# Scale and shift applied to x itself, and conditioning sums contracted on TensorE

## What was changed

- Once SC1 and SH1 are known for a block of 128 features, VectorE multiplies and adds them onto x (turned, in xraw), in halves of 512 tokens; the split into high and low comes after that. The key weights are split like all others, and there is no key bias. h_own is copied out of xt by ScalarE.
- SC1 and SH1 (mod1), GT1 and SC2 are contracted over features by TensorE. The stationary operand is the conditioning vector's 128 values, each repeated over 32 columns, so that one matmul writes 32 PSUM partitions; four of them, each into its own 32 partitions (a column group), take four different panels (mod1) or four quarters of a row (GT1, SC2). ScalarE copies the mod1 rows to SBUF and TensorE adds them up into columns with a vector of zeros and four ones.
- The stream has the GT1 and SC2 panels right after the key weights, ahead of all query weights (before, two query units came ahead of them), and two mod1 units instead of four ahead of x.
- The order of the key sets and their PSUM banks change, as do the waits that guard them.

```diff
...
+LATE_MODS = [("mod", m, k) for m in (GT1, SC2) for k in range(KT)]
+STREAM += LATE_MODS
+STREAM += [("w", w) for w in range(W_Q, W_V)]
...
-            def sum_mod1(kt):
-                for k in range(1, KT):
-                    pool.wait_ge(mod1_scaled, KT * MOD1_POOL.index(kt) + k + 1)
-                    if k > 1:
-                        pool.wait_ge(*mod1_done(kt, k - 1))
-                    pool.tensor_tensor(mod1_row(kt), mod1_row(kt), mod1_panel(kt, k), ALU.add).then_inc(mod1_added[1], 1)
             for i in range(TT):
                 token_scale(i)
-            for kt in MOD1_POOL:
-                sum_mod1(kt)
             for n in range(2 * HEADS):
-                if n == 4:
-                    for k in range(1, KT):
-                        pool.wait_ge(sc2_scaled, k + 1)
-                        if k > 1:
-                            pool.wait_ge(sc2_added, k - 1)
-                        pool.tensor_tensor(sc2_sum[:, :], sc2_sum[:, :], staged_unit(POS["mod", SC2, k]), ALU.add).then_inc(sc2_added, 1)
...
-                elif unit[1] < W_Q:
-                    u = unit[1] % KEY_UNITS
-                    act.wait_ge(mods1_done, u + 1 if unit[1] < W_K23 else KEY_UNITS)
-                    for i in range(2):
-                        last = act.activation(split_part(s, 0)[:, half(i)], staged_unit(p)[:, half(i)], ACT.Copy,
-                                              scale=gains[:, 0, 2 * u + i:2 * u + i + 1])
-                    last.then_inc(hi_made, 1)
...
-            def mod1_scale(kt, first=0, end=KT):
-                for k in range(first, end):
-                    if k % 4 == 0:
-                        act.wait_ge(*arrived(POS["mod1", kt, k // 4]))
-                    act.activation(mod1_panel(kt, k) if k else mod1_row(kt), mod1_panel(kt, k), ACT.Copy, scale=cond[:, k:k + 1])\
-                        .then_inc(mod1_scaled, 1)
...
+            def read_x(i):
+                act.wait_ge(xt_turned, 2 * i + 1)
+                act.activation(xraw[:, 0:4, chunk(i)], four(bank[XT_BANKS[2 * i]][:, :]), ACT.Copy).then_inc(xt_raw[0], 1)
+            def read_mod1(kt):
+                act.wait_ge(mod1_acc, 2 * kt + 2)
+                act.activation(mod1_rows[:, kt, :], mod1_sum(kt), ACT.Copy).then_inc(mod1_read, 1)
+            def h_high(kt, part):
+                act.wait_ge(h_made, h_count(kt, part))
+                act.activation(xt[:, 0, kt, half(part)], xraw[:, kt, half(part)], ACT.Copy).then_inc(h_hi, 1)
...
+            act.wait_ge(h_lo, h_count(KT - 1, 0))
+            for x in range(2):
+                last = act.activation(h_own[:, x, :, :], xt[:, x, :, chunk(0)].bitcast(F32), ACT.Copy)
+            last.then_inc(h_own_done, 1)
+            weights_hi(W_K23 + 2, 2)
             weights_hi(W_Q, 2)
-            for k in range(KT):
-                panel = staged_unit(POS["mod", SC2, k])
-                act.wait_ge(*arrived(POS["mod", SC2, k]))
-                if k == 0:
-                    act.wait_ge(h_own_done, 1)
-                act.activation(panel if k else sc2_sum[:, :], panel, ACT.Copy, scale=cond[:, k:k + 1]).then_inc(sc2_scaled, 1)
...
+            for k in range(KT):
+                last = v.tensor_scalar(cond_cols[:, k, :], ones[:, 0:QUAD], cond[:, k:k + 1], None, ALU.mult)
+            last.then_inc(cond_cols_done, 1)
+            for g in range(GROUPS):
+                last = v.tensor_scalar(quad_rows[:, g, :], ones[:, :], ident[:, g * QUAD:g * QUAD + 1], None, ALU.mult)
+            last.then_inc(quads_done, 1)
+            def read_x(i):
+                dve.wait_ge(xt_turned, 2 * i + 2)
+                v.tensor_scalar(xraw[:, 4:8, chunk(i)], four(bank[XT_BANKS[2 * i + 1]][:, :]), 1.0, None, ALU.mult).then_inc(xt_raw[1], 1)
+            def make_h(kt, part):
+                dve.wait_ge(xt_raw[kt // 4], 4 * part + 4)
+                dve.wait_ge(mods1_done, kt + 1)
+                x = xraw[:, kt, half(part)]
+                v.tensor_scalar(x, x, gains[:, 0, kt:kt + 1], shifts[:, 0, kt:kt + 1], ALU.mult, ALU.add).then_inc(h_made, 1)
...
+            def h_low(kt, part):
+                dve.wait_ge(h_hi, h_count(kt, part))
+                low(xt[:, 1, kt, half(part)], xraw[:, kt, half(part)], xt[:, 0, kt, half(part)]).then_inc(h_lo, 1)
...
-            def sum_mod1(kt, ks):
-                for k in ks:
-                    if k % 4 == 0:
-                        dve.wait_ge(*arrived(POS["mod1", kt, k // 4]))
-                    if k == 0:
-                        dve.wait_ge(cond_done, 1)
-                        v.tensor_scalar(mod1_row(kt), mod1_panel(kt, 0), cond[:, 0:1], None, ALU.mult).then_inc(mod1_added[0], 1)
-                    else:
-                        dve.wait_ge(*mod1_done(kt, k - 1))
-                        v.scalar_tensor_tensor(mod1_row(kt), mod1_panel(kt, k), cond[:, k:k + 1], mod1_row(kt), ALU.mult, ALU.add)\
-                            .then_inc(mod1_added[0], 1)
-            def add_key_bias(unit):
-                pair, u = divmod(unit, KEY_UNITS)
-                into = key_bias_rows[pair]
-                dve.wait_ge(*arrived(POS["w", unit]))
-                for i in range(2):
-                    kt = 2 * u + i
-                    w = staged_unit(POS["w", unit])[:, half(i)]
-                    if kt == 0:
-                        v.tensor_scalar(into, w, shifts[:, 0, 0:1], None, ALU.mult).then_inc(key_bias_added, 1)
-                    else:
-                        dve.wait_ge(key_bias_added, KT * pair + kt)
-                        v.scalar_tensor_tensor(into, w, shifts[:, 0, kt:kt + 1], into, ALU.mult, ALU.add).then_inc(key_bias_added, 1)
...
+                sums = mod1_sum(kt)
+                v.scalar_tensor_tensor(gains[:, 0, kt:kt + 1], sums[:, 0:1], bias1[:, 0, kt:kt + 1], gain32[:, 0, kt:kt + 1],
+                                       ALU.add, ALU.mult)
+                v.tensor_tensor(shifts[:, 0, kt:kt + 1], sums[:, 1:2], adab[SH1][:, kt:kt + 1], ALU.add).then_inc(mods1_done, 1)
...
+            for kt in range(2, KT):
+                for part in range(2):
+                    make_h(kt, part)
+                if kt % 2 == 0:
+                    weights_lo(W_K01 + kt // 2, 1)
+                for part in range(2):
+                    h_low(kt, part)
+                if kt + 1 < KT:
+                    mods1(kt + 1)
...
-                v.scalar_tensor_tensor(k_even, even, bias_even, cos, ALU.add, ALU.mult)
-                v.scalar_tensor_tensor(k_odd, even, bias_even, sin, ALU.add, ALU.mult)
-                v.scalar_tensor_tensor(odd_sin, odd, bias_odd, sin, ALU.add, ALU.mult)
-                v.scalar_tensor_tensor(odd_cos, odd, bias_odd, cos, ALU.add, ALU.mult).then_inc(k_read, 1)
+                v.tensor_tensor(k_even, even, cos, ALU.mult)
+                v.tensor_tensor(k_odd, even, sin, ALU.mult)
+                v.tensor_tensor(odd_sin, odd, sin, ALU.mult)
+                v.tensor_tensor(odd_cos, odd, cos, ALU.mult).then_inc(k_read, 1)
...
+            def read_late_mods():
+                dve.wait_ge(late_acc, len(LATE_MODS))
+                dve.wait_ge(bias_in, 16)
+                v.tensor_tensor(late_rows[:, :], bank[LATE_BANK][:, :], bias_rows[:, :], ALU.add).then_inc(late_made, 1)
...
-            dve.wait_ge(xt_read, 2)
-            for kt in range(KT):
-                last = v.tensor_scalar(h_whole[:, kt, :], h_whole[:, kt, :], gains[:, 0, kt:kt + 1], shifts[:, 0, kt:kt + 1],
-                                       ALU.mult, ALU.add)
-            last.then_inc(h_scaled, 1)
-            dve.wait_ge(h_own_hi, 1)
-            low(h_own[:, 1, :, :], h_whole[:, :, :], h_own[:, 0, :, :]).then_inc(h_own_done, 1)
             rope(3)
+            rope(4)
+            read_late_mods()
             weights_lo(W_Q, 2)
-            for k in range(KT):
-                mod_step(GT1, k, gt1_sum[:, :])
-                if k == 1:
-                    take_key_bias(1)
-            bias_step(GT1, gt1_sum)
...
-            def mod1_sums(u):
-                if u:
-                    pe.wait_ge(mods1_done, u)
-                for kt in (2 * u, 2 * u + 1):
-                    pe.wait_ge(*mod1_done(kt, KT - 1))
-                    for m in range(2):
-                        last = mm(bank[SUM_BANK][:, KT * m + kt:KT * m + kt + 1], mod1_row(kt)[:, chunk(m)], ones[:, 0:1],
-                                  start=True, stop=True)
+            def mod1_rows_acc(kt):
+                if kt:
+                    pe.wait_ge(mods1_done, kt)
+                for i in range(2):
+                    pe.wait_ge(*arrived(POS["mod1", kt, i]))
+                    for g in range(GROUPS):
+                        last = mm(mod1_sum(kt)[g * QUAD:(g + 1) * QUAD, :], cond_cols[:, GROUPS * i + g, :], mod1_panel(kt, GROUPS * i + g),
+                                  start=i == 0, stop=i == 1)
+                    last.then_inc(mod1_acc, 1)
+            def mod1_cols(kt):
+                pe.wait_ge(mod1_read, kt + 1)
```

(248 more changed lines are left out.)

188 lines of the change are left out of this document (43 added, 145 removed).

## The computation

```python
cond = jax.nn.silu(c)                                   # (1, 1024)
mod = cond @ ada_w[l] + ada_b[l]                        # (1, 6 * 1024)
sh1, sc1, gt1, sh2, sc2, gt2 = [m[:, None, :] for m in jnp.split(mod, 6, axis=-1)]
h = rms_norm(x, norm_mix_g[l]) * (1.0 + sc1) + sh1      # x (1, 1024, 1024)
...                                                     # q, k, v, g = h @ w_in (1024 x 6144)
q = rotate_pairs(q, cos, sin)
k = rotate_pairs(k, cos, sin) * (RET_DK ** -0.5)
o = retention_scan(q, k, v)                             # 4 heads, causal decay
y = (jax.nn.silu(g) * rms_norm(o)) @ w_out
x = x + (1.0 + gt1) * y
h = rms_norm(x, norm_mlp_g[l]) * (1.0 + sc2) + sh2
x = x + (1.0 + gt2) * squared_relu_mlp(h, mlp_w1[l], mlp_w2[l])
return rms_norm(x, final_norm_g)
```

## The kernel as it stood

| | |
|---|---|
| time before, median of 2 runs | 425.77 us (425.14 to 426.4) |
| profiled execution: its time, span of its slowest core (3) | 427.1 us, 425.3 us |
| spans of all cores | 419.7 to 425.3 us |
| PE busy | 374.7 us (88%), 1656 instructions |
| DVE busy | 333.7 us (78%), 424 instructions |
| ACT busy | 226.2 us (53%), 330 instructions |
| POOL busy | 78.1 us (18%), 75 instructions |
| mean granted TensorE clock of the slowest core | 0.913 of full speed |
| HBM read | 103.67 MB, 245 GB/s over the span |

### Profiler output for the unedited kernel

One profiled execution on the slowest core, in us unless ns is written; L12 is line 12 of the kernel. 1 busy time (PEld: TensorE's weight loads), 2 busy tenths in 40 slices (PEclk: granted clock), 3 DMA queues, 4 the chain that ended last, 5 costly groups with the idle time before them and its releaser, 6 DMA issues.

```text
span 425.3 us, 4715 instructions; the slowest of 8 cores (419.7 to 425.3 us)
## 1 busy us (share of the span) xinstructions
PE 374.7 (88%) x1656; PEld 308.6 (73%) x1656; DVE 333.7 (78%) x424; ACT 226.2 (53%) x330; POOL 78.1 (18%) x75
## 2 busy tenths in 40 slices
PE   0369799999899547999999999999969999999993
PEld 0367588888688425789888887888848888888882
DVE  3699954698966999973799629989768879787784
ACT  1587333023233424755452139788269797786862
POOL 0237340053857663000000000011010000000000
PEclk9988889999998999988998999889897889898898
DMA  7998892214599669999689964699999999999301
GB/s 202 333 328 267 244 306 64 55 44 148 162 288 307 190 183 279 304 332 327 225 246 339 334 220 158 200 293 329 325 340 342 311 328 343 334 329 304 120 0 49
DMA packets 29052, 104.51 MB, mean 246 GB/s; under 512 B 3490, under 2 KB 3618, under 8 KB 28900
## 3 DMA queue, kind: packets, MB, share of 16 engines
q1 hardware_dynamic: 28516, 102.83, 74.8%
q0 software_dynamic: 368, 1.31, 1.0%
q10 hardware_dynamic: 144, 0.07, 0.1%
HBM read 103.67 MB, written 0.52 MB: 245 GB/s over the span
## 4 chain that ended last, share of the span: by engine, by line
PE 39%; issue 28%; DVE 21%; DMA 6%; ACT 2%; POOL 1%; SPq 1%; POOLq 0%; DVEq 0%; ACTq 0%
PE bank L1122 11%; PE bank L1123 10%; PE bank L1124 10%; DVE wsplit L737 4%; DMA stage<-mod_in 4%; PE bank L1307 4%; DMA stage<-xtok_in 3%; DVE gt_sum L865 2%; DVE xt L737 2%; DVE mod_rows L795 2%; DVE krot L892 1%; DVE scratch L895 1%; DVE krot L893 1%; DVE scratch L894 1%; DVE wsplit L750 1%
## 5 line engine op out<-in xcount | busy, mean ns | idle before, releaser
L737 DVE TENSOR_TENSOR wsplit<-stage,wsplit 128x1024 fp32r<-128x1024 f32 x55 | 72.1, 1346 | 12.8 <-ACT wsplit L511 12.5
L511 ACT ACTIVATE wsplit<-stage 128x1024 fp32r<-128x1024 f32 x55 | 56.8, 1060 | 38.7 <-PE bank L1124 24.8
L1122 PE MATMUL bank<-xt,wsplit 128*128 128x512 f32 x128 | 54.1, 423 | 5.3 <-DVE wsplit L750 3.1
L1123 PE MATMUL bank<-xt,wsplit 128*128 128x512 f32 x128 | 52.8, 413 | 0.0
L1124 PE MATMUL bank<-xt,wsplit 128*128 128x512 f32 x128 | 52.8, 412 | 0.0
L737 DVE TENSOR_TENSOR wsplit<-mlp_stage,wsplit 128x1024 fp32r<-128x1024 f32 x32 | 37.4, 1221 | 8.4 <-ACT wsplit L511 8.2
L1122 PEld LDWEIGHTS bank<-xt,wsplit 128*128 128x128 f32 x128 | 25.9, 203 | 11.9 <-DVE wsplit L750 3.5
L511 ACT ACTIVATE wsplit<-mlp_stage 128x1024 fp32r<-128x1024 f32 x32 | 31.8, 1055 | 0.8 <-PE bank L1124 0.8
L1122 PE MATMUL bank<-wsplit,h_own 128*128 128x512 f32 x48 | 20.6, 430 | 12.8 <-DVE wsplit L737 10.0
L1122 PE MATMUL bank<-wsplit,h2t 128*128 128x512 f32 x64 | 28.0, 437 | 2.6 <-DVE h2t L737 2.6
L1124 PEld LDWEIGHTS bank<-xt,wsplit 128*128 128x128 f32 x128 | 25.9, 203 | 5.8
(11 more groups left out here) (191 smaller groups left out, 853.7 us busy)
## 6 DMA issues: line engine op xcount, KB each, us to landing
stage<-weights_in SPq DMA_DIRECT2D x60, 512.0 KB, 9.2
stage<-mod_in SPq DMA_DIRECT2D x34, 512.0 KB, 7.2
mlp_stage<-weights_in SPq DMA_DIRECT2D x32, 512.0 KB, 10.3
rows_stage<-weights_in SPq DMA_DIRECT2D x15, 512.0 KB, 10.5
stage<-xtok_in SPq DMA_DIRECT2D x9, 512.0 KB, 13.7
zt_stage<-weights_in SPq DMA_DIRECT2D x8, 512.0 KB, 9.7
x_stage<-weights_in SPq DMA_DIRECT2D x7, 512.0 KB, 10.5
zt_stage<-mod_in SPq DMA_DIRECT2D x6, 512.0 KB, 13.2
```

Source lines behind the costliest of these rows:

```text
L511: act.activation(split_part(s, 0), staged_unit(p), ACT.Copy).then_inc(hi_made, 1)
L737: return v.tensor_tensor(into, value, high.bitcast(F32), ALU.subtract)
L1122: mm(into, stationary(0), moving(0), start=start, stop=False)
L1123: mm(into, stationary(0), moving(1), start=False, stop=False)
```

## Expected

The prediction took PE to be waiting for DVE around the change. Idle time back (14 us) plus an earlier start (3) less new PE matmuls (12) gave about 5 us gained: 421 us, range 409 to 434.

## Measured

Run time went up by 2.5%.

The change makes the kernel slower: 438.25 us (median of 11 runs, 435.09 to 441.22) against 426.59 us for the kernel before (median of 10, 425.14 to 429.88). The ratio is 1.0251, with a 95% interval of 1.021 to 1.0292. The profiled execution took 438.65 us. The experiments ran on two chips with a higher granted clock, on both of which the kernel before takes 413 us; there each kernel is compared with the kernel before on its own chip, and executions in which some cores ran at about 0.92 of full clock or less beside others at about 0.98 are left out, which are 5 of 14 of the kernel before and 6 of 9 of the kernel with ScalarE's order changed.

What follows compares the result with a forecast made beforehand.

Steps and rivals of the forecast that it cites:

- 14 of 19.6 us of PE's idle time come back: Keys and queries: with sums and key bias off DVE, about 14 us of PE's 19.6 us idle time return.
- the four stretches that were summed: Windows 20 to 40, 40 to 60, 140 to 160 and 160 to 180 us, together holding 19.6 us of PE idle.
- The chain PE, ACT, PE, DVE, ACT, DVE: Early stretch, each feature block: this chain remains, so only about 14 of 19.6 us of PE idle come back.
- The 5 us of gain that were forecast: Whole kernel: 14 + 3 - 12, about 5 us gained.
- The gain at the start, 3 us: Ahead of x: two stream units fewer, 512 KB each at 302 GB/s, start the first stage about 3 us earlier.
- The price of the new matmuls, 12 us: PE: 128 new matmuls in 32 sets, 14 us if each set runs together, counted as 12 since some falls in waits.
- The strongest case on the other side: PE: column groups run one after another, 55 us, giving about 450 us; chance of over 2% slower put at 0.20.
- Later stages hand the difference on: After the changed stages: later stages are untouched and pass the gain of about 5 us on.

## Looking back

### Why the prediction was wrong

Predicted were 421 us, with 409 to 434; measured were 438.25.

**The step that failed: 14 of 19.6 us of PE's idle time come back, and the rest is all that the chain to each block of h costs.** The waits for weight splits that the kernel before had in the queries and gates did go, as forecast, with 51 us less work on DVE. In the four stretches that were summed PE's idle time fell by 9.8 us: all 12.8 us from 140 to 180 us came back, and from 20 to 60 us there were 3.0 us more. But the keys got 16.3 us of waits for h, against 0.4 us for x before (8.1 us of waits of all kinds), and from 60 to 100 us, where PE had been full and which the sum left out, it now idled 8.6 us. The chain PE, ACT, PE, DVE, ACT, DVE of a block was named, and priced at the 5.6 us that the sum left idle; what stands in front of it in the engines' orders was not looked at.

**The main cause of the slowdown is one line's place in ScalarE's order.** ScalarE copies the SC1/SH1 sums of the next block ahead of the high part of h of this block; TensorE makes those sums only behind its last products of the block before, and then waits at once for the h that ScalarE holds back: 3.40 us for each even block and 1.75 for each odd one, 13.7 us in the loop. With only that copy moved behind the high parts of h, PE waited 2.6 us for h instead of 16.3, and the kernel took 398.4 to 401.1 us, where the change as it is took 420.5 to 424.2 and the kernel before 412.1 to 414.4 on such a chip. With the sums made one step earlier on TensorE instead, which shortens the same wait from the other end, 8.3 us of waits were left and the time was 408.2 us. So the rest of the change is worth about 3% of gain (on three executions), and this order turns it into 2% to 2.5% of loss. The 5 us of gain that were forecast would have been sized too low without this stall: 3% is about 13 us.

**Not in the prediction at all: a wait costs more than its length.** 13.7 us of waits were worth 22 us. Behind the wait of 3.40 us at 65 us the key matmuls of the slowest core started every 0.43 us, at TensorE's lower level of 1.2 GHz, for 6 us, and then every 0.23 us, at the upper level of 2.4 GHz. The granted clock from 60 to 80 us was 0.81 there, against 0.96 before; side by side on one chip it was 0.83 for the change as it is and 1.00 with the copy moved, on the slowest core of each. The Trainium skill ("TensorE: Matmul & The Clock Gate", Part 1) has the clock throttled by default and released by activity; the trace agrees: lower level behind the wait, upper level again after 6 us of matmuls. Of the 384 key matmuls 41 stood at the lower level on the core whose span was 436.7 us, and 13 on the one whose span was 424.8, with the same waits for h.

**The gain at the start, 3 us, was sized too low.** The first key product came 9.4 us earlier (22.7 against 32.1 us). The first transpose of x came 4.8 us earlier (12.9 against 17.7 us), and from there to the first key product it took 4.6 us less. The prediction has only the two stream units fewer ahead of x. That DVE has no SC1/SH1 sums between its steps on x, and that the first key products need only four tiles of x and one block of h, is a likely reason for the rest; no run takes these apart.

**The price of the new matmuls, 12 us, was too low as busy time and too high as time lost.** Four matmuls of 256 columns in four column groups were reckoned at 0.43 us a set, as if they ran together, 14 us in all; the 32 sets took 18.3 us, 0.57 us each, on the slowest core. The strongest case on the other side, that the four run one after another (128 x 0.43 = 55 us), did not happen. The Trainium skill ("TensorEngine Tiling (Array Packing)", Key Properties) says that tiles can run in parallel, and the trace agrees: eight of these matmuls took 1.04 us, where eight in a row would be 3.4 us at 0.43 each. In time they cost next to nothing: with the order on ScalarE mended, cutting them to a third (17.2 to 6.3 us on core 0) left the kernel at 399.4 us, against 398.4 to 401.1 us with all of them. Nobody should take the 18 us off the result as "cost of the sums".

**Later stages hand the difference on: right.** From the first score matmul to the end it is 232.6 us before and 233.2 after.

### What to carry to other kernels

When work moves to a chain over several engines, write down each engine's order around it and ask of every instruction what waits behind it: an instruction that is not needed now, but has to wait for an engine that will in turn wait for what stands behind it, stalls both. The sign in a profile is a stretch where all engines are idle for a good part, because they work one after another; the list of waits of each engine then names the instruction, and moving it alone is the test. Busy time added to an engine with waits around it is no price until a run without it is faster, and a wait on TensorE is to be priced with the slower clock that follows.

### What the runs showed of the hardware

- Four fp32 matmuls of 128 x 32 by 256 columns in four column groups, contracting over all 128 partitions, took 0.52 to 0.57 us together, where one alone is estimated at 0.43 us (half of the 0.86 us that a matmul of 512 columns took in the kernel before).
- How much clock the same waits cost differs from core to core of one execution: with the same 16.3 us of waits for h, 13 key matmuls took over 0.40 us on one core of the kernel after and 41 on another, and the first query product came at 156.0 and 164.7 us. Without the waits in the loop all eight cores were within 3.5 us there, and their spans within 3.0 us (393.5 to 396.5).
- The first key product behind the column group sums takes 0.34 us to the next one's start, where the following ones take 0.23 us. The same 0.34 us stands behind a wait of 1.75 us, so how much of it is the switch is open.
- The kernel before took 426.6 us beside the kernel after, and 413.3 us on the two chips of the experiments; its cores' mean granted clock was 0.901 to 0.915 in its profiled execution, and 0.955 to 0.98 in those behind the 413.3 us.
